# Whole-row cache loads, an earlier window for tile 0's one-hots, and four-token compares for tile 1 in a one-layer hybrid attention and expert step

## The chip, the core and the metric

One core of a Trainium2 chip runs the whole program. The metric is the device time of one execution in microseconds (us), smaller being better. The engines are PE (TensorE), DVE (VectorE), ACT (ScalarE), POOL (GpSimd) and SP (SyncE); SP and POOL issue nearly all transfers, on queues of their own (q1 for SP, q0 for POOL), and sixteen DMA engines serve both.

## What is computed

384 tokens go through one layer: 256 tokens of a new stream (tiles 0 and 1, 128 tokens each) and 8 running streams with 16 new tokens each (tile 2, "sample"), whose caches hold 128 earlier keys and values per stream and branch. All in f32.

```
h = rmsnorm(x);  proj = h @ w_in            # q, k, v of branches A and B, indexer, gates
A: top-k keys per query by the indexer's score, softmax attention over them
B: attention over the chunk's band with a learned bias by distance
x += (sig(gA) * (oA @ w_br_a) + sig(gB) * (oB @ w_br_b)) @ w_out
q = rmsnorm(x) @ w_pq                       # 8 heads; each picks 16 of 16384 experts
a = gelu(u[e] . h) * g                      # u, v: 16384 rows of 1024
x += sum over the 128 picks of a * v[e]
```

For the sample tile, branch A's and B's keys of a stream are its 128 cached rows and its 16 new ones; `cache_a_k`, `cache_a_v`, `cache_b_k`, `cache_b_v` are (8 streams, 128 keys, 8 heads x 64), so one key's row is 512 floats (2 KB) and one pair of heads is 128 of them (512 B).

## The kernel before, in words

**Rows.** Every token has 128 picks (SLOTS) in a tile. The dots with `u` are taken for all three tiles by gathers: row n is a transfer of 128 x 4 KB that POOL issues (L711) into a ring of six buffers (`rows_ring`), DVE multiplies and sums it (L1748) and frees the buffer by `row_used`. There are 384 of these; then 128 gathers of `v` rows follow for the sample tile alone, summed on DVE by L1753.

**Tiles 0 and 1 do without gathers of v.** Their gate values are laid into a dense table per token, 128 x 128 experts (`dense[t]`), and at the end PE multiplies this table with the whole of `peer_v`, in 128 blocks of 128 rows: `product` (L1362), 4 products a block and 442 us of PE in all. SP loads the blocks into four buffers in `ring0` (L602), the first four at once when the sample's queries are done, each later one when `block_used` frees its buffer. `product` reads its weights as `dense[t][:, :, b]`, a stride of 128 floats. It starts when `dense_put` has reached 64.

**The dense table** (`dense_weights` in ACT, PE and DVE) is built in 32 groups (TGROUPS) of four tokens (TOKENS) for each tile. For each token PE multiplies a one-hot of the pick's second key number (`hot2`) with the one-hot of its first one scaled by the gate value (`hot1`), 128 x 128 x 128 (L1347), into one of two PSUM banks, and ACT copies the bank into the arena (`put`, L972). The one-hots are made differently. For tile 0 DVE compares both key numbers of four tokens at once in 16 bits with `places4` (L1727, 1024 elements), and ACT copies the second to `hot2` (L993) and scales the first into `hot1` token by token (L1000). For tile 1 ACT makes `hot2` from the distance |place - key| (L997) and a Relu of 1 minus that (L1004), and DVE makes `hot1` by a compare-and-multiply for each token (L1735). `hot1`, `hot2`, `both` and the banks have two buffers each, and the engines wait for each other through `compared`, `hot1_ready`, `hot2_ready`, `built` and `dense_put`.

**Places.** After the first tile each engine's order of instructions is written out through places. A place is four gathered rows: after every second row DVE issues those steps of its side work (`between`) whose place has come, and POOL, ACT and PE have lists of steps with the same places. A step with place 42.5 stands on DVE behind row 171; it waits for its semaphores at that point of its engine's order, and everything behind it on the engine waits too. `SAMPLE_AT` and the like hold the places of a tile's steps, `QUERY` and `ROUTE` those of the expert choice, and `DENSE` for tile t: the place of the turning of its keys, the place of group 0, and how many groups go to one place (`dense_at`).

**SP's queue** is written out too, and is served in order: weights of 2 MB into two alternating ring slots (L467, each waiting for the last use of its slot), and in between the sample's caches (`cache_load`, L527): for each branch and pair of heads one load of keys and one of values, 512 KB each, in packets of 512 B, double-buffered in `raw` and `vc`. PE's `scores` turns the keys of a pair (L1034), multiplies (L1155, L1162) and signals `pair_scored`; `values` uses the loaded values (L1200, L1206) and signals `pv_done`. DVE lays out the queries for a pair one place ahead of it and waits there for the pair before the last.

Of the kernel before, what the change touches and what calls it, by code (L numbers as in the profile page):

```python
# [8 lines left out]
BF16 = mybir.dt.bfloat16  # L9
U32 = mybir.dt.uint32  # L10
U16 = mybir.dt.uint16
ALU = mybir.AluOpType
# [3 lines left out]
P = 128  # L16
# [61 lines left out]
class Lane:  # L78


    def __init__(self, name, group, t, hT, qT, kT, keys, values, ikT, iqT, oT, merged, merge_tmp, mergedT, gates, h2T,
# [27 lines left out]
                 values_a=[27.5, 28, 28.5, 29.5], heads_b=26.5, score_b=[29.5, 31, 32.5, 33.5], soft_b=36.5,  # L109
                 values_b=[39, 39.5, 40.5, 41], gates=[34, 35, 38, 41], gate_copy=[37.5, 37.5, 38.5, 41.5],  # L110
# [25 lines left out]
DENSE = [(35, 44, 1.8), (64, 64.5, 4)]  # L136
# [16 lines left out]
def build(nc, i, o):  # L153

    with ExitStack() as ctx:
# [82 lines left out]
        raw = part(0, 2048).rearrange("p (s b c) -> p s b c", s=2, b=STREAMS)  # L238
        kT = [chunks(part(2048 + 1024 * n, 1024), PAIRS) for n in range(2)]
        kcT = part(2048, 2048).rearrange("p (s b c) -> p s b c", s=2, b=STREAMS)  # L240
# [4 lines left out]
        vc = part(4096, 2048).rearrange("p (s b c) -> p s b c", s=2, b=STREAMS)  # L245
# [70 lines left out]
        both = part(22528, 1024).bitcast(BF16).rearrange("p (s a k t) -> p s a k t", s=2, a=2, t=TOKENS)  # L316
        places4 = part(23552, 256).bitcast(BF16).rearrange("p (k t) -> p k t", t=TOKENS)
        keys16 = part(23808, 128).bitcast(BF16).rearrange("p (a n) -> p a n", a=2)
# [139 lines left out]
        def _(sp):  # L458
# [54 lines left out]
            def cache_load(what, n):  # L513

                br, hp = divmod(n, PAIRS)
                src = i[f"cache_{'ab'[br]}_{what}"][0].rearrange("b k h d -> k b (h d)")[:, :, hp * P:hp * P + P]
                if n >= 2:

                    b2, hp2 = divmod(n - 2, PAIRS)
                    if what == "k":  # L520
                        sp.wait_ge(to(C, "transposed"), batch(C, "cache", b2, hp2, 1) + 1)
                    elif n < 6:
                        sp.wait_ge(to(C, "pv_done"), b2 * PAIRS + hp2 + 1)
                    else:
                        sp.wait_ge(to(C, "transposed"), batch(C, "cache", 1, hp, 1) + 1)
                dst = raw if what == "k" or n >= 6 else vc
                sp.dma_start(dst[:, n % 2], src).then_inc(S(f"{what}cache_in{n % 2}"), 16)  # L527
# [29 lines left out]
            sp.wait_ge(to(GL, "heads_ready"), 4)  # L557
            cache_load("k", 0)
            cache_load("k", 1)
# [4 lines left out]
            for name in ("out0", "out1"):  # L564
                weights("second", name)

            sp.wait_ge(to(B, "pv_done"), 2 * PAIRS)
            sp.wait_ge(to(C, "index_done"), 1)
            cache_load("v", 0)
            cache_load("v", 1)  # L570
            cache_load("k", 2)
            cache_load("k", 3)
            weights("second", "pq0")
            weights("second", "pq1")
            cache_load("k", 4)
            cache_load("k", 5)
            weights("second", "pq2")
            cache_load("v", 2)
            cache_load("v", 3)
            weights("second", "pq3")  # L580
            cache_load("v", 4)
            cache_load("v", 5)
            cache_load("k", 6)
            weights("sample", "gate0")
            cache_load("k", 7)
            for name in ("gate1", "gate2", "gate3"):
                weights("sample", name)
                if name == "gate1":
                    cache_load("v", 6)
                    cache_load("v", 7)  # L590
# [1217 lines left out]
```

## Time and profile before

| | us |
|---|---|
| three runs | 1306.46, 1313.95, 2206.62; median 1313.95 |
| the profiled execution | 1311.09 |
| its span (first to last instruction) | 1309.3 |
| busy in the span: PE, DVE, POOL, ACT | 1086.3, 952.7, 665.7, 318.5 |
| mean granted clock of PE | 0.907 of full speed |

The DMA moved 460.63 MB in the span. A view of instructions has a line per group: start, duration, engine, source line, operation, written tile, read tiles, count, and in brackets the idle time before it with what ended it. In a row of windows the engines stand in the order PE, PEld (weight loads), DVE, ACT, POOL. A row of a DMA queue gives packets, MB and the share of the sixteen engines' time; a row of a load gives the KB of each and the median us from issue to landing. A share of the DMA is the mean busy share of the sixteen engines; it may exceed 1 a little where packets of two queues overlap in the record.

### The profile page before, as it was taken

Reading aid. Unit: us, or ns where it says so; the run is one execution under the profiler, and the core shown is the slowest. Engines: PE = TensorE matmul, PEld = TensorE weight load, DVE = VectorE, ACT = ScalarE, POOL = GpSimd, SP = SyncE. Lnnn points to the kernel's source line nnn. Section 1 sums busy time; section 2 is a strip of 40 time slices with the busy share of each in tenths; the row PEclk is TensorE's granted clock in tenths of the full one; section 3 lists DMA queues with packets and bytes.
Section 4 is the critical chain, followed back from the end, with each engine's and each line's share of the span. In section 5 each row is a group of like instructions: output and inputs, shape, how many; then the busy total and the mean of one; then the engine's idle time right before and its main releaser. Section 6 shows DMA issues by size and latency. Waiting matters only on the chain.

```text
span 1309.3 us, 12979 instructions
## 1 busy us (share of the span) xinstructions
PE 1086.3 (83%) x4321; PEld 725.8 (55%) x4321; DVE 952.7 (73%) x2063; ACT 318.5 (24%) x844; POOL 665.7 (51%) x570
## 2 busy tenths in 40 slices
PE   6899999897768668564787737799999999999997
PEld 3344673443334567332456736666666666666665
DVE  3621288987699798996887999988966566666666
ACT  1332123232411212031556539920000000000000
POOL 2200058357465665566687565567644554444442
PEclk9999998998979879686887977789999999999999
DMA  9986589859999999999999987789999999999998
GB/s 334 359 304 228 208 307 363 335 204 381 354 372 340 393 331 382 375 382 349 369 375 328 367 314 248 231 309 405 401 410 410 409 410 409 410 409 409 409 409 332
DMA packets 167348, 460.63 MB, mean 352 GB/s; under 512 B 14913, under 2 KB 36849, under 8 KB 167025
## 3 DMA queue, kind: packets, MB, share of 16 engines
q0 software_dynamic: 74784, 271.66, 54.7%
q1 hardware_dynamic: 92496, 188.14, 38.8%
q8 instruction: 34, 0.56, 0.2%
q14 instruction: 34, 0.27, 0.1%
HBM read 453.41 MB, written 6.34 MB: 351 GB/s over the span
## 4 chain that ended last, share of the span: by engine, by line
DMA 39%; PE 25%; DVE 17%; ACT 8%; POOL 4%; SPq 4%; issue 3%; DVEq 0%; ACTq 0%; POOLq 0%
DMA rows_ring<-in_peer_v,expert 16%; DMA rows_ring<-in_peer_u,expert 13%; DVE rows_ring L1748 7%; PE accumA L1062 5%; POOL rows_ring L711 4%; PE accumB L1062 3%; DMA ring<-in_w_in 3%; ACT hot L997 3%; DVE x L1753 2%; PE accumB L1083 2%; PE wide L1310 2%; DMA arena<-in_cache_b_k 2%; PE wide L1222 2%; DMA arena<-in_w_out 2%; ACT arena L744 2%
## 5 line engine op out<-in xcount | busy, mean ns | idle before, releaser
L711 POOL DMA_INDIRECT rows_ring<-in_peer_u,expert x384 | 497.3, 1295 | 335.6 <-DVE dots L1748 240.6
L1748 DVE CUSTOM_DVE_ANT_0 rows_ring<-rows_ring,arena 128x1024 f32<-128x1024 f32 x384 | 459.6, 1224 | 119.3 <-DMA rows_ring<-in_peer_u,expert 116.5
L1362 PE MATMUL wide<-ring,arena 128*128 128x512 f32 x1024 | 441.9, 594 | 0.7 <-issue 0.7
L1362 PEld LDWEIGHTS wide<-ring,arena 128*128 128x128 f32 x1024 | 302.4, 296 | 139.8 <-issue 4.0
L1753 DVE SCALAR_TENSOR_TENSOR x<-rows_ring,dots,x 128x1024 f32<-128x1024 f32 x128 | 164.4, 1285 | 94.3 <-DMA rows_ring<-in_peer_v,expert 93.7
L711 POOL DMA_INDIRECT rows_ring<-in_peer_v,expert x128 | 125.7, 982 | 136.9 <-DVE x L1753 126.5
L1034 PE MATMUL transB<-ident,arena 128*128 128x128 f32 x165 | 31.1, 315 | 45.5 <-ACT arena L744 17.0
L744 ACT ACTIVATE arena<-transB 128x512 f32<-128x512 f32 (+2 forms) x44 | 24.7, 564 | 126.6 <-PE transB L1034 126.6
L1034 PEld LDWEIGHTS transB<-ident,arena 128*128 128x128 f32 x165 | 21.2, 159 | 53.7 <-ACT arena L744 19.6
L1347 PE MATMUL accumA<-arena,hot 128*128 128x128 f32 x128 | 23.0, 337 | 28.6 <-ACT arena L1000 18.4
L1062 PE MATMUL accumA<-ring,arena 128*128 128x512 f32 (+1 forms) x96 | 41.7, 593 | 5.2 <-DMA ring<-in_w_in 3.2
L626 POOL TENSOR_SCALAR ssx<-ssx 128x1 f32<-128x1 f32 x6 | 1.3, 212 | 87.6 <-ACT rows_ring L732 78.8
L1062 PE MATMUL accumA<-arena 128*128 128x512 f32 x80 | 40.8, 670 | 5.4 <-ACT accumA L782 2.7
L1310 PE MATMUL wide<-arena 128*128 128x128 f32 x320 | 41.0, 293 | 0.8 <-ACT arena L744 0.8
L1000 ACT ACTIVATE arena<-arena,turned 128x128 f32<-128x128 bf16 x128 | 41.7, 399 | 0.0
L1310 PEld LDWEIGHTS wide<-arena 128*128 128x128 f32 x320 | 40.6, 210 | 1.0 <-issue 1.0
L997 ACT ACTIVATE hot<-iota,turned 128x128 f32<-128x128 f32 x128 | 40.6, 392 | 0.0
L1347 PEld LDWEIGHTS accumA<-arena,hot 128*128 128x128 f32 x128 | 20.5, 242 | 32.2 <-issue 32.2
L1735 DVE TENSOR_SCALAR gain<-iota,turned 128x128 f32<-128x128 f32 x128 | 35.7, 364 | 3.4 <-PE accumA L1347 3.4
L1347 PE MATMUL transA<-gain,hot 128*128 128x128 f32 x128 | 27.7, 384 | 12.0 <-ACT hot L1004 11.8
L1347 PE MATMUL transA<-arena,hot 128*128 128x128 f32 x128 | 20.5, 310 | 19.1 <-issue 15.2
L1347 PE MATMUL accumA<-gain,hot 128*128 128x128 f32 x128 | 25.2, 358 | 12.7 <-ACT hot L1004 12.7
(297 smaller groups left out, 1410.1 us busy)
## 6 DMA issues: line engine op xcount, KB each, us to landing
ring<-in_peer_v SPq DMA_DIRECT2D x128, 512.0 KB, 6.8
arena<-in_w_in SPq DMA_DIRECT2D x15, 2048.0 KB, 15.7
ring<-in_w_in SPq DMA_DIRECT2D x9, 2048.0 KB
arena<-in_w_pq SPq DMA_DIRECT2D x7, 2048.0 KB, 17.4
ring<-in_w_pq SPq DMA_DIRECT2D x5, 2048.0 KB
arena<-in_w_out SPq DMA_DIRECT2D x4, 2048.0 KB, 14.3
arena<-in_w_br_a SPq DMA_DIRECT2D x3, 2048.0 KB, 13.2
ring<-in_w_br_b SPq DMA_DIRECT2D x3, 2048.0 KB
```

The source lines that it names most:

```text
L711: pool.indirect_dma_start(rowbuf[:, n % ROWS, :], None, u_rows if n < U_ROWS else v_rows, index).then_inc(S(f"rows{n % ROWS}"), 16)
L744: ins = act.activation(dst, src, ACT.Copy)
L997: act.activation(hot2[:, n % 2, j * P:j * P + P], iota[:, :], ACT.Abs, bias=turned[:, 1, tok:tok + 1]).then_inc(S("apart"), 1)
L1000: ins = act.activation(hot1[0][:, g % 2, j * P:j * P + P], both[:, g % 2, 0, :, j], ACT.Copy, scale=turned[:, 2, tok:tok + 1])
L1034: ins = pe.transpose(L.trans[n % count][:, m * P:m * P + P], src, ident[:, :])
L1062: ins = pe.matmul(accum[u % 2][:, 0:GROUPS[g][2]], L.hT[:, c, :], slot_weights(G.name, name)[:, c, :], start=c == 0, stop=c == DC - 1)
L1310: ins = pe.matmul(L.query_banks[k % 2][:, 0:P], slot_weights(L.name, f"pq{q}")[:, c, k * P:k * P + P], L.h2T[:, c, :], start=c == 0, stop= ...
L1347: ins = pe.matmul(built[(g + 1) % 2][:, j * P:j * P + P], hot2[:, n % 2, j * P:j * P + P], hot1[t][:, n % 2, j * P:j * P + P], start=True, ...
L1362: return pe.matmul(wide[:, 2 * t + half, :], dense[t][:, :, b], vblock[:, b % VBLOCKS, half * 512:half * 512 + 512], start=b == 0, stop=b ...
L1735: ins = v.tensor_scalar(hot1[t][:, n % 2, j * P:j * P + P], iota[:, :], turned[:, 0, tok:tok + 1], turned[:, 2, tok:tok + 1], ALU.is_equal ...
L1748: v.tensor_tensor_reduce(row, row, h2[:, t, :], 1.0, 0.0, ALU.mult, ALU.add, dots[:, t, k:k + 1]).then_inc(S("row_used"), 1)
L1753: v.scalar_tensor_tensor(out=x1[:, SAMPLE, :], in0=row, scalar=dots[:, SAMPLE, k:k + 1], in1=x1[:, SAMPLE, :], op0=ALU.mult, op1=ALU.add). ...
```

## The change

- The sample's caches come as whole key rows: one buffer `cached` (8 streams x 512 floats, arena 2048 to 6144) for keys and values of both branches in turn; each of the four caches in four loads of two streams, 512 KB each, in packets of 2 KB, all counted in one semaphore `cache_in`. `kcT` moves to arena 0 to 2048. The first score of a branch, and the first value product, waits for all four loads of its cache.
- The order of SP's queue changes with it, and the sample's places for branch B's scores, softmax, values and two gates.
- Tile 0's one-hots start at place 42.5 with 2.3 groups to a place (44 and 1.8 before). The group of tokens 16 to 31 now waits for the sample's `pv_done`.
- Tile 1's are compared by DVE four tokens at once, as two instructions: the first key in 16 bits into `both`, the second straight into `hot2` in f32, with the four tokens interleaved (`p (k t)`); ACT scales the first into `hot1`. PE reads `hot2` for tile 1 with a stride of four. They run 4.8 groups to a place instead of 4.
- The one-hot buffers of tile 1 lie in `ring0` 2048 to 3456, where blocks 2 and 3 of `peer_v` go: block 2 waits for `built` 64. The two copies of the turned keys on ACT become one.

```diff
-                 values_a=[27.5, 28, 28.5, 29.5], heads_b=26.5, score_b=[29.5, 31, 32.5, 33.5], soft_b=36.5,
-                 values_b=[39, 39.5, 40.5, 41], gates=[34, 35, 38, 41], gate_copy=[37.5, 37.5, 38.5, 41.5],
+                 values_a=[27.5, 28, 28.5, 29.5], heads_b=26.5, score_b=[31.5, 32.5, 33.5, 34.5], soft_b=37,
+                 values_b=[39.5, 40, 40.5, 41], gates=[34, 35, 38.5, 41], gate_copy=[38, 38, 39, 41.5],
...
-DENSE = [(35, 44, 1.8), (64, 64.5, 4)]
+DENSE = [(35, 42.5, 2.3), (64, 64.5, 4.8)]
...
+            def cache_load(n, pairs=range(PAIRS)):
+                src = i["cache_" + ("a_k", "a_v", "b_k", "b_v")[n]][0].rearrange("b k h d -> k b (h d)")
+                for m in pairs:
+                    if n == 0:
+                        sp.wait_ge(*[(to(B, "logits_done"), 2), (to(B, "logits_done"), 2), (to(C, "index_done"), 1),
+                                     (to(B, "pv_done"), 2 * PAIRS)][m])
+                    elif n == 2:
+                        sp.wait_ge(to(C, "pv_done"), PAIRS)
                     else:
+                        sp.wait_ge(to(C, "transposed"), batch(C, "cache", n // 2, PAIRS - 1, 1) + 1)
+                    sp.dma_start(cached[:, 2 * m:2 * m + 2, :], src[:, 2 * m:2 * m + 2, :]).then_inc(S("cache_in"), 16)
...
-            cache_load("k", 0)
-            cache_load("k", 1)
+            cache_load(0, [0, 1])
             weights("second", "br_b")
             sp.wait_ge(to(B, "logits_read"), 2)
             load_bias(bias[:, 1], P, 127, "sample_bias_in")
...
+            cache_load(0, [3])
+            weights("second", "out0")
+            weights("second", "out1")
+            cache_load(0, [2])
             weights("second", "pq0")
             weights("second", "pq1")
...
+            cache_load(1)
             weights("second", "pq2")
...
             weights("second", "pq3")
...
+            cache_load(2)
+            for name in ("gate0", "gate1", "gate2"):
                 weights("sample", name)
...
+            cache_load(3)
+            weights("sample", "gate3")
...
+                elif b == 2:
+                    sp.wait_ge(S("built"), 2 * TGROUPS)
...
-                        pe.wait_ge(S(f"kcache_in{n % 2}"), 16 * (n // 2 + 1))
+                        pe.wait_ge(S("cache_in"), 64 * (2 * br + 1))
...
-                        pe.wait_ge(S(f"vcache_in{n % 2}"), 16 * (n // 2 + 1))
+                        pe.wait_ge(S("cache_in"), 64 * (2 * br + 2))
...
+                    second = hot2[:, n % 2, :].rearrange("p (k t) -> p t k", t=TOKENS) if t else chunks(
+                        hot2[:, n % 2, :], TOKENS)
...
-                        ins = pe.matmul(built[(g + 1) % 2][:, j * P:j * P + P], hot2[:, n % 2, j * P:j * P + P],
+                        ins = pe.matmul(built[(g + 1) % 2][:, j * P:j * P + P], second[:, j, :],
                                         hot1[t][:, n % 2, j * P:j * P + P], start=True, stop=True)
...
-                    for j, tok in enumerate(tokens_of(t, g)):
-                        ins = v.tensor_scalar(hot1[t][:, n % 2, j * P:j * P + P], iota[:, :], turned[:, 0, tok:tok + 1],
-                                              turned[:, 2, tok:tok + 1], ALU.is_equal, ALU.mult)
-                    signal(ins, "hot1_ready1")
+                    signal(v.tensor_tensor(both[:, g % 2, 0], keys16[:, 0, four].unsqueeze(1).to_broadcast(each), places4,
+                                           ALU.is_equal), "compared")
+                    v.wait_ge(S("built"), n - 1)
+                    signal(v.tensor_tensor(hot2[:, n % 2, :].rearrange("p (k t) -> p k t", t=TOKENS),
+                                           keys16[:, 1, four].unsqueeze(1).to_broadcast(each), places4, ALU.is_equal),
+                           "hot2_ready1")
```

## Rows read from the trace of the kernel before

**Rows 1.** The page: GB/s in 40 equal slices of the span

```profile
GB/s 334 359 304 228 208 307 363 335 204 381 354 372 340 393 331 382 375 382 349 369 375 328 367 314 248 231 309 405 401 410 410 409 410 409 410 409 409 409 409 332
```

**Rows 2.** Windows: length, each engine's busy us and instructions, PEclk, DMA share, GB/s

```profile
295.00:784.00 489.00, 331.69 (x2085) 235.23 (x2083) 413.15 (x981) 160.09 (x387) 303.12 (x228) 0.83 0.98 361
783.00:857.00 74.00, 50.87 (x248) 43.55 (x248) 70.64 (x195) 72.66 (x193) 43.21 (x34) 0.73 0.75 241
884.00:1290.00 406.00, 406.00 (x947) 279.43 (x946) 268.66 (x378) 5.28 (x8) 206.36 (x199) 1.00 1.03 408
600.00:716.00 116.00, 75.85 (x313) 52.03 (x312) 90.54 (x151) 56.39 (x142) 80.29 (x62) 0.75 0.96 359
716.00:784.00 68.00, 40.76 (x322) 38.36 (x321) 65.02 (x196) 33.21 (x87) 41.92 (x33) 0.89 0.94 340
```

**Rows 3.** Timeline of PE: branch A's last values, a group of tile 1, the products

```profile
495.03 1.06 PE L1206 MATMUL accumB<-arena 128*64 128x16 f32 x32
...
792.38 2.08 PE L1347 MATMUL transA<-gain,hot 128*128 128x128 f32 x8 [1.15 <-ACT hot L1004]
...
860.21 40.31 PE L1362 MATMUL wide<-ring,arena 128*128 128x512 f32 x89 [0.73 <-issue]
```

**Rows 4.** Timeline of the end: PE's last products, DVE's last sums

```profile
1284.47 17.68 PE L1362 MATMUL wide<-ring,arena 128*128 128x512 f32 x40
...
1295.18 8.23 DVE L1753 SCALAR_TENSOR_TENSOR x<-rows_ring,dots,x 128x1024 f32<-128x1024 f32 x6 [0.80 <-DMA rows_ring<-in_peer_v,expert]
```

**Rows 5.** Windows of L1748 alone: length, DVE's busy us and records, PEclk, DMA, GB/s

```profile
0.00:407.00 407.00, 102.70 (x172) 0.93 0.86 315
0.00:511.00 511.00, 155.88 (x261) 0.92 0.89 323
...
0.00:860.20 860.20, 352.47 (x589) 0.86 0.90 327
```

**Rows 6.** Waits of DVE, 295 to 784 us: us in total, times, longest

```profile
DVE rows_ring L1748 <- DMA rows_ring<-in_peer_u,expert: 57.5, 56, 3.6
```

**Rows 7.** DMA: q1 in 412 to 423, in 427 to 442; a load's landing, whole span

```profile
q1 hardware_dynamic: 1387, 0.70, 22.3%
...
q1 hardware_dynamic: 1203, 2.43, 42.9%
...
arena<-in_cache_b_k SPq DMA_DIRECT2D x4, 512.0 KB, 27.6
```

**Rows 8.** Groups of instructions by form: busy us, mean ns of one, idle before

```profile
L1362 PEld LDWEIGHTS wide<-ring,arena 128*128 128x128 f32 x1024 | 302.4, 296 | 139.8 <-issue 4.0
...
L1727 DVE TENSOR_TENSOR arena<-arena 128x1024 bf16<-128x1024 bf16 x32 | 22.1, 690 | 0.4
...
L1062 PEld LDWEIGHTS accumB<-arena,x 128*128 128x128 f32 x48 | 9.1, 190 | 11.5 <-issue 11.5
...
L1682 DVE TENSOR_TENSOR arena<-arena 128x512 uint16<-128x512 uint16 x10 | 4.2, 421 | 0.0
...
L1612 DVE TENSOR_TENSOR arena<-x,gain 128x512 f32<-128x512 f32 x6 | 4.2, 692 | 0.2
```

**Rows 9.** Timeline of DVE in tile 1's stage: two rows, two groups, a row

```profile
803.32 1.23 DVE L1748 CUSTOM_DVE_ANT_0 rows_ring<-rows_ring,arena 128x1024 f32<-128x1024 f32 x1
...
804.47 2.24 DVE L1735 TENSOR_SCALAR gain<-iota,turned 128x128 f32<-128x128 f32 x8
806.52 1.23 DVE L1748 CUSTOM_DVE_ANT_0 rows_ring<-rows_ring,arena 128x1024 f32<-128x1024 f32 x1
```

**Rows 10.** Timeline of ACT: in a group of tile 0, and in tile 1's stage

```profile
687.07 1.29 ACT L1000 ACTIVATE arena<-arena,turned 128x128 f32<-128x128 bf16 x4
688.26 0.58 ACT L972 ACTIVATE arena<-accumA 128x512 f32<-128x512 f32 x1
...
804.28 1.27 ACT L997 ACTIVATE hot<-iota,turned 128x128 f32<-128x128 f32 x4
...
806.60 1.27 ACT L997 ACTIVATE hot<-iota,turned 128x128 f32<-128x128 f32 x4
```

More of the change, by code:

```diff
@@ L946, in dense_weights @@
                 bank = built[0][:, 0:3 * P].rearrange("p (a n) -> p a n", a=3)
-                act.activation(turned[:, 1, :], bank[:, 1, :], ACT.Copy, scale=-1.0 if t else 1.0).then_inc(
-                    S("turned_copied"), 1)
-                act.activation(turned[:, 0::2, :], bank[:, 0::2, :], ACT.Copy).then_inc(S("turned_copied"), 1)
+                both, _, keys16 = hot_space[t]
+                act.activation(turned[:, :, :], bank, ACT.Copy).then_inc(S("turned_copied"), 1)
                 def put(g):
@@ L1145, in scores @@
                         yield AT["sample"]["score_" + "ab"[br]][hp]
-                        pe.wait_ge(S(f"kcache_in{n % 2}"), 16 * (n // 2 + 1))
+                        pe.wait_ge(S("cache_in"), 64 * (2 * br + 1))
                         for half in range(2):
-                            transposes(C, ("cache", br, hp, half), [raw[:, n % 2, b]
+                            transposes(C, ("cache", br, hp, half), [cached[:, b, hp * P:hp * P + P]
                                                                     for b in range(4 * half, 4 * half + 4)])
@@ L1719, in dense_weights @@
                     n = t * TGROUPS + g
-                    if t == 0:
-                        if g == 0:
-                            v.wait_ge(S("keys16_ready"), 1)
-                        elif g > 1:
-                            v.wait_ge(S("hot1_ready0"), g - 1)
-                        four = slice(tokens_of(0, g)[0], tokens_of(0, g)[0] + TOKENS)
-                        each = [P, 2, P, TOKENS]
-                        signal(v.tensor_tensor(both[:, g % 2], keys16[:, :, four].unsqueeze(2).to_broadcast(each),
-                                               places4.unsqueeze(1).to_broadcast(each), ALU.is_equal), "compared")
-                        continue
@@ new lines, in dense_weights @@
+                    first = tokens_of(t, g)[0]
+                    four, each = slice(first, first + TOKENS), [P, P, TOKENS]
+                    if t == 0:
+                        signal(v.tensor_tensor(both[:, g % 2], keys16[:, :, four].unsqueeze(2).to_broadcast([P, 2] + each[1:]),
+                                               places4.unsqueeze(1).to_broadcast([P, 2] + each[1:]), ALU.is_equal), "compared")
+                        continue
+                    signal(v.tensor_tensor(both[:, g % 2, 0], keys16[:, 0, four].unsqueeze(1).to_broadcast(each), places4,
+                                           ALU.is_equal), "compared")
```

109 lines of the change are left out of this document (34 added, 75 removed).

## The prediction

> **What bounds the kernel now.** I read the page's 40 slices first [rows 1]: the GB/s have holes up to about the tenth slice (the first tile, worked off by PE), lie between 330 and 390 up to the 24th, fall to 248, 231 and 309, and stand at 409 from there to the end. The windows give the same stretches with their engines [rows 2]: in 295 to 784 us the DMA engines at 0.98 and 361 GB/s, DVE busy 413 of 489 us; in 783 to 857 DMA 0.75 and 241 GB/s, with DVE and ACT nearly without a gap; then 1.03 and 408 GB/s with PE busy throughout. I take 1.03 as what a full DMA shows.
>
> The last 450 us have two bounds that lie on each other. PE's products start at 860.21 and end at 1302.1 without a gap [rows 3, 4]; the sums of gathered rows on DVE end at 1303.4 [rows 4], then the stores close the span. For the DMA: at 860.2 rows 0 to 294 of 512 were done (589 records, two each [rows 5]), and four of the 128 blocks are loaded without waiting for PE. So some 217 rows and 124 blocks of 524 KB remain, 341 x 1.28 us (524 KB at 408 GB/s) = 437 us: the transfers end at 1297, the sums some us behind. A change that only starts PE earlier gains nothing; one that saves DMA time or DMA holes gains until PE's chain is met. So I forecast through the DMA and check PE afterwards.
>
> In 295 to 784 neither DVE nor DMA is free: 57.5 of the 76 us that DVE is idle are waits for gathered rows [rows 6]. A place is four rows: by [rows 5] place 21.5 is at 407 us (172/8), 32.6 at 511, 73.6 at 860, so some 8 us each.
>
> **The caches, DMA time.** In 412 to 423 us queue q1 moved 1387 packets, nearly all of 512 B, in 22.3% of 16 engines x 11 us: 28.3 ns each. In 427 to 442, with a weight's 2 KB packets, 1203 took 42.9% of 16 x 15 us: 85.6 ns each [rows 7]. The sixteen loads stay sixteen of 512 KB, but 16384 packets become 4096: 16384 x 28.3/16 = 29.0 us against 4096 x 85.6/16 = 21.9 us, 7.1 us less. Where DVE is the limit this buys nothing. Bounds 0 and 7.1; I take 5.
>
> **The caches, waits.** Added: the first score pair of each branch waits for all 2 MB of keys instead of 512 KB, in PE's order, and so before the outputs, gates and queries behind it. Branch a: the third quarter waits for the index products (laid up to place 19.5) and stands behind out1's 2 MB. 2.6 MB at the rate of 427 to 442 (2.43 MB in 15 us beside gathers [rows 7]) take 16 us; two places up to 21.5 are 16 too, and the index products run a little late: some 3 us of wait. Branch b: its keys may be loaded when values_a has ended, 496.1 now [rows 3]; 2 MB land 13 us later, at 509. Place 31.5 is at about 502, and DVE asks for the first pair's end (some 5 us after the keys) at place 32.5, 511: 3 us late. The ring of six rows covers part of such a stop. Bounds 0 and 22 (see the rivals); I take 2. The value loads and, behind them in SP's queue, pq2, pq3, gate3 and br_a wait for all transposes of the branch; 3.5 and 5 places (28 and 40 us) lie between that and the use, against 13 us of load. I cost it at nothing; if that cover is gone, PE waits for w_pq.
>
> **Tile 0's one-hots.** The same 32 groups, none cheaper, run from place 42.5 to 56.4 instead of 44 to 61.8. A compare keeps DVE 0.61 us (690 ns [rows 8], less the 0.08 by which the next one starts before its end [rows 9]). After place 56.4 5.4 places x 1.8 = 10 compares vanish, 6 us, from a stretch where DVE is busy 65.0 of 68 us and the DMA at 0.94; they go into 600 to 716, DVE 90.5 of 116 us, DMA 0.96 [rows 2], where DVE waits for rows anyway. The DMA's hole in the late stretch is (1.03 - 0.94) x 68 = 6 us. ACT is free half the time there (56.4 of 116). But PE holds a group back during a projection, and at 2.3 groups a place two buffers carry less of that than at 1.8: some compares will wait for ACT, beside waits for rows. Bounds: a gain of 6, a loss of 4; I take a gain of 4.
>
> **Tile 1's one-hots.** Now 32 groups take 784 to 857, 73 us, while 32 rows pass. The pace is ACT's: 2.32 us a group (804.28 to 806.60 [rows 10]), 74 us. DVE stands close beside it: two rows at 1.15 and eight compares in 2.05 us [rows 9], 4.4 of the 4.6 us of a half place. After: ACT loses four distances and the Relu, and gets four scaled copies of tile 0's form, 1.19 us, beside the 0.58 of laying down [rows 10]: 1.77 us, 57 us for 32. DVE gets one compare of 512 with 16-bit output, 0.34 us (421 ns less 0.08), and one that writes f32. No row compares 16-bit into f32 at this size: 0.34 if it goes like L1682, 0.61 if like L1612, which writes f32 (692 ns) [rows 8]. I take 0.61, the row with that output. A half place is then 2 x 1.15 + 2.4 x 0.95 = 4.6 us, and 13.3 of them 61 us. PE has 1.6 us a group (50.87 us/32 [rows 2]), 2.08 in its slower ones [rows 3], the stretch's granted clock being 0.73: 51 to 67 us. Three engines at 57 to 61 with two buffers will wait for each other; bounds 56 and 76 (rivals), I take 66, half way from DVE's sum to where no more is won.
>
> The Trainium skill (VectorE: DVE Perf Modes, "What auto-detection actually checks") says that the engine takes two packed elements a cycle only if every tensor is 16 bits wide. By it the f32 output would leave the second compare at the slow rate, as in the sum above; without it DVE would need 52 us and the stage would be ACT's.
>
> For the DMA this is 7 us shorter, but only 26.7 rows pass in it instead of 32, 2.4 us a row as before. The 5.3 rows left over cost 6.8 us later, and blocks 2 and 3, whose buffers now hold the one-hots, 2.6: 7 - 6.8 - 2.6 = a loss of 2. For PE it is a gain of 7. At 56 us the DMA gains 8, at 76 it loses 12.
>
> **Sum**, against the profiled execution's 1311.09 us (span 1309.3; the three runs' median, 1313.95, is 2.9 above it): -5 + 2 - 4 + 2 = -5, about 1306 us. PE's check: its products start 7 us earlier by the first terms and 7 by the last, at 846, and end at 1288, ten before the last row.
>
> **Rivals.** *Stage at ACT's pace*: both compares fast, or few waits among the buffers; 10 more, and no wait for keys: 1294. For it: ACT sets the pace now, not DVE. Against: DVE has 0.2 us to spare in a half place. *Hidden*: DVE sets the middle, so packets and shift give 2 or 3, which waits eat: 1311. For it: DVE at 96% in 716 to 784. Against: 57.5 us of waits for rows. *Slower: PE's strided weights.* Tile 1's second one-hots now lie four tokens apart, and PE reads its weights from them with a stride. The products read theirs with a stride, at 296 ns a load, where others of the same shape take 190 [rows 8]. Eight loads a group: 0.85 us, and PE goes from 1.6 to 2.4 a group, 76 us for 32, above every other engine; the stage then loses 12 instead of 2: 1316. It decides from 2.1 us a group on. For it: the 296 is uniform over 1024 loads. Against: they stride by 512 B, these by 16, and loads lie under matmuls. *Slower: whole-cache waits.* If keys take 27.6 us, the median of cache_b_k [rows 7], b's land at 524 for 506 and a's some 4 us late: 22 us of PE, with DVE stopped behind its own waits: 1306 - 2 + 22 = 1326. It decides from about 9 us on, the gain of the other terms. Against: those loads had four times the packets.
>
> **How the numbers follow.** Forecast (1298 to 1310) 0.42; ACT's pace (1284 to 1298) 0.16; hidden (1309 to 1313) 0.13; strided weights (1311 to 1322) 0.17; whole-cache waits (1318 to 1340) 0.12. The range 1285 to 1326 leaves out half of the last and a little at the lower end. 2%, about what a measurement of this kernel tells from no change, is 26 us from 1313.95: below 1288 a third of the fast rival and some chance of several gains at once, 0.10; above 1340 only waits beyond those priced, 0.05; 0.85 between.
>
> **What would show it.** Right: packets under 2 KB down by 16384; tile 1's stage 60 to 70 us with ACT no longer full; the DMA at 1.03 to the end and PE done 5 to 15 us before the last row; no compare of tile 0 past place 57. Wrong: PE over 9 us at cache_a_k or cache_b_k with DVE idle behind it; groups on PE above 2.1 us; the f32 compare at 0.42; place 65 no earlier than 784.

## The result, and the profile after

| | us |
|---|---|
| kernel before, median beside the changed one | 1310.2 |
| changed kernel, four runs | 1320.34, 1324.78, 1332.19, 1332.36; median 1328.49 |
| ratio, 95% interval | 1.0155, 1.0108 to 1.0202 |
| the profiled execution of the changed kernel, its span | 1332.19, 1330.4 |

One of the four runs behind the 1310.2 took 2206.62 us, and the ratio leaves it out.

The change costs some 20 us; the prediction was 1306 with a range up to 1326. In the changed kernel the line numbers are smaller: the rows' dots are L1728 (L1748 before), tile 1's products of one-hots L1326 (L1347), the dense product L1341 (L1362), the sums of `v` rows L1733 (L1753), the sample's scores L1139 (L1162), the layout of queries on DVE L1394 (L1415).

First the page's GB/s in 40 slices, beside [rows 1], and the hardware queue's packets, MB and share:

```profile
GB/s 337 345 332 231 201 340 353 259 217 397 406 373 361 353 296 335 331 394 322 360 362 302 379 300 224 200 340 391 403 400 410 409 410 409 409 409 409 410 409 320
...
q1 hardware_dynamic: 80208, 188.14, 37.5%
```

The queue had 92496 packets before: 16384 short ones went and 4096 long ones came, so the loads do what they say. But slices 15, 16, 17 and 19 (466 to 632 us) show 296, 335, 331 and 322, where 331, 382, 375 and 349 stood, and the valley of tile 1's stage is deeper (224 and 200, before 248 and 231). The windows show both, and the stretch of the products behind them, beside [rows 2]:

```profile
500.00:540.00 40.00, 25.91 (x208) 23.11 (x208) 26.00 (x90) 10.16 (x21) 15.35 (x12) 0.83 0.90 342
...
798.00:871.00 73.00, 64.63 (x256) 61.16 (x256) 62.49 (x119) 56.02 (x156) 36.97 (x28) 0.77 0.65 208
870.00:1310.00 440.00, 438.52 (x1020) 300.93 (x1020) 292.41 (x447) 7.37 (x11) 224.45 (x215) 1.00 1.02 404
```

The same 40 us of the kernel before, for the first of them:

```profile
500.00:540.00 40.00, 24.32 (x228) 22.45 (x226) 38.05 (x131) 8.30 (x16) 24.40 (x18) 0.84 1.05 383
```

From 500 to 540 DVE is busy 26 us where it was 38, and its rows go with it. Its waits from 420 to 560 us (total, times, longest) say what it stands still for; after, then before:

```profile
DVE arena L1394 <- PE wide L1139: 16.8, 3, 7.5
DVE rows_ring L1728 <- DMA rows_ring<-in_peer_u,expert: 11.8, 9, 4.2
```

```profile
DVE rows_ring L1748 <- DMA rows_ring<-in_peer_u,expert: 15.1, 14, 3.4
DVE arena L1574 <- PE wide L1162: 1.2, 1, 1.2
```

The three waits for score pairs are new. Row 128 (place 32) starts at 508.3 instead of 506.1, row 144 (place 36) at 554.5 instead of 540.1: 46.2 us between them instead of 34.0. This distance is the reading to go by, as row 128 by itself starts anywhere from 502.8 to 513.2 in the runs in which nothing ahead of it was changed. SP's queue and PE show where they come from; SP issues branch b's keys, PE turns them:

```profile
499.85 1.91 SPq L529 DMA_DIRECT2D arena<-in_cache_b_k  x4
```

```profile
508.77 1.95 PE L1287 MATMUL transA<-arena,ring 128*128 128x128 f32 x16
517.01 1.09 PE L1011 MATMUL transB<-ident,arena 128*128 128x128 f32 x4 [6.29 <-DMA arena<-in_cache_b_k]
...
521.18 3.14 PE L1139 MATMUL wide<-arena 64*128 64x128 f32 x32
524.25 2.05 PE L1287 MATMUL accumA<-arena,ring 128*128 128x128 f32 x16
...
533.87 3.58 PE L1139 MATMUL wide<-arena 64*128 64x128 f32 x32
```

The keys are there 17.2 us after their issue, the first pair's scores end 7.3 us after that, at 524.3, and the second pair's only at 537.4: the second half of a quarter of the queries (L1287) and its router scores stand between them in PE's order, 5.2 us, and the pair itself takes 8. PE's own wait is 6.3 us; DVE's first two are 7.5 and 5.9, each with rows queued behind them.

The second loss is in tile 1's stage. Its first product of one-hots starts at 798.3, its last at 870.6: 72.3 us, where it was 73.6 before (785.5 to 859.1). Of PE's weight loads (minimum/median/maximum ns, first and last start):

```profile
L1326 PEld LDWEIGHTS transA<-arena,hot x128: 186/192/338, 624.8 to 734.0; 128*128 128x128 f32 x128
L1326 PEld LDWEIGHTS accumA<-gain,hot x128: 307/329/332, 798.3 to 868.2; 128*128 128x128 f32 x128
```

The first line is tile 0, two levels by the granted clock; the second is tile 1, strided: 307 to 332 throughout, none short. In the window 798 to 871 PE is now the fullest engine (64.6 of 73 us, 50.9 of 74 in [rows 2]), ACT is not (56.0, before 72.7), and the DMA share is 0.65 instead of 0.75, as fewer rows pass.

The end follows from this by the count that the prediction used:

```profile
0.00:871.00 871.00, 345.42 (x577) 0.87 0.87 319
```

This is the window of L1728 alone. 577 records are 288.5 rows, so 223.5 rows are left, and 126 blocks, as blocks 2 and 3 now wait for the one-hots: 349.5 x 1.28 us = 447 us behind 871, where the products are about to start: 1318. The last sums end 6 us later, as before:

```profile
1307.07 7.21 PE L1341 MATMUL wide<-ring,arena 128*128 128x512 f32 x16 [0.74 <-DMA ring<-in_peer_v]
...
1319.09 5.45 DVE L1733 SCALAR_TENSOR_TENSOR x<-rows_ring,dots,x 128x1024 f32<-128x1024 f32 x4 [0.33 <-DMA rows_ring<-in_peer_v,expert]
```

The count begins 10.8 us later than the one at 860.2 [rows 5], with 6 rows and 2 blocks more still to come, 10.2 us: 21.0, where the spans differ by 21.1.

### The profile page after: what moved, and what is told of

It reads as the page before. It is cut to its first block, busy times and chain, and to the rows that moved or that the text cites. A ratio compares the mean times of both kernels' runs of the same rounds, so it can differ in the third digit from the quotient of the medians.

```text
span 1330.4 us, 12914 instructions
## 1 busy us (share of the span) xinstructions
PE 1094.3 (82%) x4321; PEld 740.4 (56%) x4321; DVE 950.5 (71%) x2000; ACT 303.0 (23%) x811; POOL 661.8 (50%) x570
## 4 chain that ended last, share of the span: by engine, by line
DMA 38%; PE 29%; DVE 19%; issue 4%; POOL 4%; ACT 4%; SPq 1%; DVEq 0%; ACTq 0%; POOLq 0%
DMA rows_ring<-in_peer_v,expert 16%; DMA rows_ring<-in_peer_u,expert 13%; DVE rows_ring L1728 9%; POOL rows_ring L700 4%; DMA ring<-in_w_in 4%; PE accumA L1039 4%; PE transA L1326 3%; PE accumA L1326 3%; PE accumB L1039 2%; PE wide L1199 2%; DVE x L1733 2%; PE wide L1287 2%; PE accumB L1060 2%; PE accumA L1060 2%; ACT arena L733 2%
## 5 line engine op out<-in xcount | busy, mean ns | idle before, releaser
L700 POOL DMA_INDIRECT rows_ring<-in_peer_u,expert x384 | 490.5, 1277 | 357.8 <-DVE dots L1728 265.2
L1728 DVE CUSTOM_DVE_ANT_0 rows_ring<-rows_ring,arena 128x1024 f32<-128x1024 f32 x384 | 459.4, 1223 | 112.8 <-DMA rows_ring<-in_peer_u,expert 109.7
L1341 PE MATMUL wide<-ring,arena 128*128 128x512 f32 x1024 | 441.8, 594 | 1.5 <-DMA ring<-in_peer_v 0.7
L1341 PEld LDWEIGHTS wide<-ring,arena 128*128 128x128 f32 x1024 | 302.6, 296 | 140.2 <-issue 4.4
L1733 DVE SCALAR_TENSOR_TENSOR x<-rows_ring,dots,x 128x1024 f32<-128x1024 f32 x128 | 164.4, 1285 | 89.0 <-DMA rows_ring<-in_peer_v,expert 87.8
L700 POOL DMA_INDIRECT rows_ring<-in_peer_v,expert x128 | 128.6, 1005 | 130.8 <-DVE x L1733 116.9
L1287 PE MATMUL wide<-arena 128*128 128x128 f32 x320 | 40.6, 292 | 5.1 <-DMA arena<-in_w_pq 4.4
L982 ACT ACTIVATE gain<-ring,turned 128x128 f32<-128x128 bf16 x128 | 41.8, 399 | 8.0 <-DVE ring L1712 8.0
L1287 PEld LDWEIGHTS wide<-arena 128*128 128x128 f32 x320 | 40.0, 208 | 5.6 <-DMA arena<-in_w_pq 4.5
L1039 PE MATMUL accumA<-arena 128*128 128x512 f32 x80 | 37.0, 617 | 6.0 <-DMA arena<-in_w_in 3.3
L1326 PE MATMUL transA<-gain,hot 128*128 128x128 f32 x128 | 33.7, 423 | 5.9 <-issue 4.6
L1326 PE MATMUL accumA<-arena,hot 128*128 128x128 f32 x128 | 24.1, 348 | 17.4 <-issue 10.4
L1326 PE MATMUL accumA<-gain,hot 128*128 128x128 f32 x128 | 33.4, 423 | 5.9 <-DVE hot L1715 3.7
L1039 PEld LDWEIGHTS accumA<-ring,arena 128*128 128x128 f32 x96 | 20.5, 219 | 31.2 <-issue 18.8
L1326 PEld LDWEIGHTS transA<-gain,hot 128*128 128x128 f32 x128 | 31.2, 328 | 8.2 <-DVE hot L1715 6.1
L1326 PEld LDWEIGHTS accumA<-gain,hot 128*128 128x128 f32 x128 | 31.3, 328 | 7.2 <-DVE hot L1715 6.1
```

Of the source, the lines that this page charges most:

```text
L700: pool.indirect_dma_start(rowbuf[:, n % ROWS, :], None, u_rows if n < U_ROWS else v_rows, index).then_inc(S(f"rows{n % ROWS}"), 16)
L982: ins = act.activation(hot1[t][:, n % 2, j * P:j * P + P], both[:, g % 2, 0, :, j], ACT.Copy, scale=turned[:, 2, tok:tok + 1])
L1039: ins = pe.matmul(accum[u % 2][:, 0:GROUPS[g][2]], L.hT[:, c, :], slot_weights(G.name, name)[:, c, :], start=c == 0, stop=c == DC - 1)
L1287: ins = pe.matmul(L.query_banks[k % 2][:, 0:P], slot_weights(L.name, f"pq{q}")[:, c, k * P:k * P + P], L.h2T[:, c, :], start=c == 0, stop= ...
L1326: ins = pe.matmul(built[(g + 1) % 2][:, j * P:j * P + P], second[:, j, :], hot1[t][:, n % 2, j * P:j * P + P], start=True, stop=True)
L1341: return pe.matmul(wide[:, 2 * t + half, :], dense[t][:, :, b], vblock[:, b % VBLOCKS, half * 512:half * 512 + 512], start=b == 0, stop=b ...
```

## The experiments

Each ratio is to the kernel before on the same chip, with its 95% interval.

### The parts by themselves

e1_caches is the kernel before with the caches' part; e2_tile1 with tile 1's part at 4.8 groups to a place; e3_tile0 with tile 0's two numbers; e4_tile1_at4 with tile 1's part at the old 4.

```diff
 # e2_tile1, beside tile 1's new compares
-DENSE = [(35, 44, 1.8), (64, 64.5, 4)]
+DENSE = [(35, 44, 1.8), (64, 64.5, 4.8)]
 # e3_tile0, alone
-DENSE = [(35, 44, 1.8), (64, 64.5, 4)]
+DENSE = [(35, 42.5, 2.3), (64, 64.5, 4)]
```

> The kernel before with the cache part of the change alone (whole key rows, its SP order, its sample places). Theory: whole-cache waits make the first 12 of the 21 us; place 64 comes 10 to 15 us later than before, DVE waits 15 us or so for PE's sample scores, the tile 1 stage stays at 73 us with 32 rows, and the time is 10 to 15 us above before. Rival, the caches are harmless and the one-hots make all of it: place 64 within 3 us, time within 3 us.

> The kernel before with the tile 1 part alone (four tokens at once, 4.8 groups to a place, blocks 2 and 3 later). Theory: PE at its lower clock level, 2.2 to 2.3 us a group, sets the stage; it stays at 72 to 76 us while 5.3 fewer rows pass, and the time is 8 to 11 us above before. Rival, all from the caches: stage 60 to 66 us, time within 3 us of before.

> The kernel before with tile 0 at place 42.5 and 2.3 groups to a place alone. Prediction's term: 4 us faster. Theory after the result: within 3 us of before, since the rows between place 43 and 64 took as long in the changed kernel. Rival, compares crowd ACT and PE: 4 us or more slower.

> The same as the tile 1 part alone, but at the old 4 groups to a place. Theory (PE sets the stage at 2.2 to 2.3 us a group): the stage stays at 72 to 74 us, now with 32 rows, and the time is 0 to 4 us above before. Rival, the form of the compares itself is slow and not the packing: 8 us or more above, as at 4.8.

| | ratio | interval |
|---|---|---|
| e1_caches | 1.0081 | 1.0052 to 1.0110 |
| e2_tile1 | 1.0077 | 1.0048 to 1.0106 |
| e3_tile0 | 1.0026 | 0.9998 to 1.0054 |
| e4_tile1_at4 | 1.0012 | 0.9987 to 1.0037 |

The first three together are 1.0185, the whole change 1.0155: caches and tile 1 carry it, half each, about 10 us. In e4 the stage is as long as in e2 (71.6 and 72.1 us from the first product to the last), and 34 rows start in it, 28 in e2 (32 in the kernel before): the difference, 0.0065 or 8.5 us, give or take 5 by the two intervals, is what it costs to pack the same groups closer when the stage doesn't get shorter. The prediction had 6.8 us for it.

Tile 0's shift moves work without gaining any. Two windows of e3_tile0, beside [rows 2]:

```profile
600.00:716.00 116.00, 82.91 (x366) 60.22 (x366) 92.86 (x153) 75.31 (x195) 74.00 (x58) 0.78 0.92 348
716.00:784.00 68.00, 36.70 (x269) 35.00 (x269) 63.73 (x194) 16.39 (x42) 42.64 (x34) 0.79 0.97 361
```

The late stretch goes from 0.94 to 0.97, and the one that takes the compares from 0.96 to 0.92: by shares 2.0 us are won, of the 6 that the forecast had for the late hole, and 4.6 lost. What holds the transfers back there was not tested.

### The keys' waits

e7_caches_late is e1 with branch b's scores and softmax 1.5 places later and its values one. e8_caches_short is e1 with three of its four caches cut by pairs of heads again, under the waits of e1.

```diff
 # e7_caches_late
-heads_b=26.5, score_b=[31.5, 32.5, 33.5, 34.5], soft_b=37,
-values_b=[39.5, 40, 40.5, 41],
+heads_b=26.5, score_b=[33, 34, 35, 36], soft_b=38.5,
+values_b=[40.5, 41, 41.5, 42],
 # e8_caches_short, where n > 0
-sp.dma_start(cached[:, 2 * m:2 * m + 2, :], src[:, 2 * m:2 * m + 2, :])
+sp.dma_start(cached[:, :, m * P:m * P + P], src[:, :, m * P:m * P + P])
```

> The kernel before with the caches' part alone, branch b's scores 1.5 places later than the change has them (33, 34, 35, 36), its softmax at 38.5 and its values at 40.5 to 42. Theory, the whole-cache waits: with the scores due where the change put them VectorE stood 12 us at the first score pairs, since keys that may only be loaded when values_a has ended land 14 to 17 us later. One and a half places, some 12 us, take most of that: VectorE's wait for score pairs falls under 4 us, and the ratio from 1.0081 to 0.998 to 1.003. Rival, the loads themselves or their order in SP's queue cost the time (weights behind the whole cache): the waits vanish and the ratio stays at 1.006 to 1.010.

> The kernel before with the caches' part alone, but three of the four cache loads (values of a, keys and values of b) are cut by head pair again, so that they come in 512 B pieces, with the waits of the change as they are. 12288 short packets take the place of 3072 of 2 KB. Theory, the packets' size is worth little here: at most 12288 x 28.3/16 - 3072 x 85.6/16 = 5.3 us, of which the waits for keys hide or show a part: ratio to the kernel before 1.006 to 1.013, where long rows gave 1.0081. Rival, the long rows are the gain that the waits hide: 1.012 to 1.016. Rival, the long packets are what costs (they crowd the gathered rows): 1.000 to 1.004.

e7: 0.9983 (0.9966 to 1.0001), 2 us under the kernel before. The same loads stand in the same order in the queue, only scores, softmax and values come later: the rival of loads and order falls. The waits of DVE from 420 to 560 us:

```profile
DVE rows_ring L1727 <- DMA rows_ring<-in_peer_u,expert: 14.7, 15, 3.9
DVE arena L1394 <- PE wide L1141: 2.7, 1, 2.7
```

e8: 1.0095 (1.0063 to 1.0127), not to be told from e1 by time; the rival that long packets crowd the rows falls, that of a hidden gain isn't quite excluded. In its profile the keys come 22.3 us after their issue and DVE waits 19.7 us for score pairs, 12.1 in e1. From row 128 to row 144 it takes 52.4 us, in e1 44.9, and in e7 34.1, as in the kernel before. So whole rows by themselves are no loss; the loss is that their scores were placed too early.

### The stride in tile 1

The second one-hots of four tokens lie with tokens innermost, so PE strides by 16 B when it reads one token's. e6_tile1_side (tile 1's part alone, 4.8) and e5_after_side (the whole change) let DVE write with a stride instead, of 512 B, so that PE's weights lie side by side. e10_tile1_swapped and e11_tile1_at4_swapped make them the moving side of PE's products and the ones scaled by ACT the weights. e13_tile1_by_token and e14_tile1_at4_by_token compare in f32 with one token's places behind the other's in memory, and nothing strides.

```diff
 # e5, e6: DVE
-hot2[:, n % 2, :].rearrange("p (k t) -> p k t", t=TOKENS)
+hot2[:, n % 2, :].rearrange("p (t k) -> p k t", t=TOKENS)
 # e10, e11: PE, t = 1 (the two compares exchange their keys)
-pe.matmul(..., second[:, j, :], hot1[t][:, n % 2, j * P:j * P + P], ...)
+pe.matmul(..., hot1[t][:, n % 2, j * P:j * P + P], second[:, j, :], ...)
 # e13, e14: DVE; PE reads chunks(hot2[:, n % 2, :], TOKENS)
-keys16[:, 1, four].unsqueeze(1).to_broadcast(each), places4, ALU.is_equal
+turned[:, 1, four].unsqueeze(2).to_broadcast([P, TOKENS, P]),
+iota[:, :].unsqueeze(1).to_broadcast([P, TOKENS, P]), ALU.is_equal
```

> The whole change, but VectorE writes tile 1's second one-hots token by token (its output then strides, TensorE's weights lie side by side); the same values are computed. Theory, strided weights: in the run after, the 256 weight loads of tile 1's stage took 307 to 332 ns whatever the granted clock, where before they took 186 to 192 or 333 to 338. Side by side they come down to those two levels, a group on TensorE takes 1.2 to 2.1 us, the stage is set by VectorE at some 61 to 66 us for 32 groups instead of 73, and the time falls by 6 to 10 us against the changed kernel, to some 1318 to 1322 (ratio to the kernel before 1.005 to 1.011). Rival, low clock: loads stay near 330 ns, groups at 2.1 us or more, the stage at 73 us, ratio 1.013 to 1.018. Second rival, the strided output is slow on VectorE: its second compare goes from 687 ns to over 800 and the stage stays at 70 us or more.

> The kernel before with tile 1's part alone at 4.8 groups to a place, and the second one-hots written token by token, so that TensorE reads its weights side by side. Beside the same part with strided weights (ratio 1.0077, stage 73 us). Theory, strided weights: stage 61 to 66 us, 7 to 12 us shorter, ratio 0.998 to 1.002. Rival, the rows packed into fewer places cost more than the stage can give: stage shorter but ratio still 1.005 or more. Rival, low clock: nothing changes, 1.0077.

> The kernel before with tile 1's part alone at 4.8 groups to a place, and the two sides of its products exchanged: the second one-hots go by ScalarE, which lays them side by side with the gain, and are the weights; the first ones, strided, are the moving side. The same tables come out. Theory, only weight loads pay for the stride: loads come back to 186 to 192 or 333 to 338 ns, VectorE's second compare stays at 0.69 us, a group on TensorE takes 1.2 to 2.1 us; VectorE's sum for half a place is 2 x 1.15 + 2.4 x 0.95 = 4.6 us, the stage 61 to 66 us instead of 73, ratio 0.998 to 1.003 (1.0077 with strided weights). Rival, a strided moving side costs TensorE as much: matmuls over 400 ns at either level, stage 70 us or more, ratio 1.005 or more.

> As the exchanged form of tile 1, at 4 groups to a place, so that 32 rows pass in the stage as before. Theory: half a place is 2 x 1.15 + 2 x 0.95 = 4.2 us on VectorE and two groups on TensorE, 2.4 to 4.2 us: the stage takes 67 to 71 us instead of 73, 3 to 6 us less, against 2.6 us for blocks 2 and 3: ratio 0.996 to 1.001 (1.0012 with strided weights). Rival, a strided moving side costs as much: 1.000 to 1.003, stage 72 us. It also tells what the packing alone costs: at 4.8 the ratio is above this one by 0.002 or more if rows that don't pass in the stage cost time later.

> The kernel before with tile 1's part alone at 4.8 groups to a place; the second one-hots are compared in f32, four tokens at once but one token behind the other in memory, so that nothing strides. Theory: the second compare stays at some 0.69 us (f32 output, as before), loads and matmuls come down to their two levels (186 to 192 or 333 to 338, 274 or 421 ns and up), and VectorE's 4.6 us for half a place set the stage: 61 to 66 us instead of 72, ratio 0.998 to 1.003. Rival, the keys read with a stride of 0 cost VectorE as the strided write did (over 0.9 us): stage 70 us or more, 1.005 to 1.008. Rival, rows that don't pass in the stage cost all that a shorter stage gives: stage 61 to 66 us and ratio 1.003 or more.

> The same at 4 groups to a place. Theory: 4.2 us of VectorE for half a place, stage 67 to 70 us instead of 73 with 32 rows in it, less 2.6 us for blocks 2 and 3: ratio 0.996 to 1.000. Rival, TensorE's groups at the lower clock (2.05 us, 4.1 for half a place) and the waits between three engines keep the stage at 72 us: 1.000 to 1.003.

| | ratio | interval | stage, us |
|---|---|---|---|
| e5_after_side | 1.0150 | 1.0119 to 1.0181 | 71.4 |
| e6_tile1_side | 1.0057 | 1.0037 to 1.0078 | 73.3 |
| e10_tile1_swapped | 1.0068 | 1.0044 to 1.0092 | 71.2 |
| e11_tile1_at4_swapped | 1.0021 | 0.9993 to 1.0050 | 70.6 |
| e13_tile1_by_token | 1.0022 | 0.9989 to 1.0055 | 66.1 |
| e14_tile1_at4_by_token | 1.0009 | 0.9984 to 1.0034 | 67.9 |

That the loads are slow by the stride and not by a low clock is seen in e4, in the one of its seven windows of 10 us with the granted clock at 1.00 (2.4 GHz), and in the groups of PE in it:

```profile
848.00:858.00 10.00, 8.66 (x36) 8.15 (x35) 1.00 0.73 229
```

```profile
848.56 2.03 PE L1347 MATMUL accumA<-gain,hot 128*128 128x128 f32 x8
851.39 2.11 PE L1347 MATMUL transA<-gain,hot 128*128 128x128 f32 x8 [0.80 <-issue]
```

A group takes 2.03 to 2.11 us at full clock, which is what an unstrided one takes in its slower form (2.08 [rows 3]) and nearly twice what it takes at the high one (1.13 in e13, 816.28). In e6 PE's loads come back to their two levels, but DVE's strided write takes 1.044 us where it took 0.685 in the changed kernel, and DVE becomes the limit, as the second rival of e5 had it:

```profile
L1346 PEld LDWEIGHTS accumA<-gain,hot x128: 186/333/338, 781.8 to 853.4; 128*128 128x128 f32 x128
...
L1735 DVE TENSOR_TENSOR hot<-ring x32: 1028/1044/1087, 780.2 to 852.3; 128x512 f32<-128x512 bf16 x32
```

In e10 the loads are short again, but the moving side pays: no matmul under 405 ns, where 272 to 275 is the high level elsewhere:

```profile
L1349 PEld LDWEIGHTS accumA<-hot,gain x128: 186/209/338, 786.4 to 855.2; 128*128 128x128 f32 x128
...
L1349 PE MATMUL accumA<-hot,gain x128: 405/405/553, 786.4 to 855.4; 128*128 128x128 f32 x128
```

Only e13 and e14 have none of the three prices, and e13's stage is the forecast one, 66.1 us. Its second compare, its loads, and the window of the stage (busy us of PE, PEld, DVE, ACT, POOL):

```profile
L1735 DVE TENSOR_TENSOR hot<-turned,iota x32: 679/682/694, 780.9 to 845.6; 128x512 f32<-128x512 f32 x32
...
L1346 PEld LDWEIGHTS accumA<-gain,hot x128: 186/192/338, 782.4 to 846.7; 128*128 128x128 f32 x128
...
782.00:850.00 68.00, 47.19 (x257) 42.41 (x258) 63.03 (x121) 55.68 (x160) 37.48 (x29) 0.79 0.68 223
```

The time is then that of the kernel before within its interval, both at 4.8 and at 4; at 4.8 it is 0.0055, 7 us, under e2. That fits the sum, in which some 7 us of a shorter stage are paid for by rows and blocks that come later; e14 should have shown a gain of 3 us and showed none that can be told.

### The parts put together again

e9_both_undone is the whole change with e7's places and 4 groups to a place. e12_late_at4_swapped is e7 with e11, e15_late_at4_by_token e7 with e14. e16_all_late_by_token is the whole change (tile 0 from 42.5, 4.8) with e7's places and e13's compare; e17_tile0_later and e18_tile0_later_at4 are e16 with tile 0 from place 43.5, at 4.8 and at 4.

```diff
 # e17, beside e16
-DENSE = [(35, 42.5, 2.3), (64, 64.5, 4.8)]
+DENSE = [(35, 43.5, 2.3), (64, 64.5, 4.8)]
```

> The whole change with two numbers of it undone: branch b's scores, softmax and values 1.5 places later, and tile 1 at 4 groups to a place as before, not 4.8. Theory: the loss is the sum of two parts, keys that come too late for VectorE (0.8%) and a stage of tile 1 that stays as long with fewer rows in it (0.8%), and nothing else in the change weighs. With both undone the ratio is that of the three parts that are left, 0.998 x 1.001 x 1.003, so 0.999 to 1.005. Rival, the parts act on each other (tile 0's earlier compares meet the waits for keys): 1.007 to 1.012.

> The version that the runs so far point to: caches in whole rows with branch b's scores 1.5 places later, tile 0 as before, tile 1 compared four tokens at once at 4 groups to a place with the sides of its products exchanged. Theory, the parts add up: 0.998 x 0.998, so ratio 0.992 to 0.999, some 1300 to 1308 us. Rival, what the caches' part gains ahead of tile 1's stage is taken back behind it, as TensorE's products set the end: 0.999 to 1.003.

> The best version by the runs so far: caches in whole rows with branch b's scores 1.5 places later, tile 0 as before, tile 1 at 4 groups to a place with nothing strided. Theory, the parts add up: 0.998 x 0.998, ratio 0.993 to 0.998. Rival, the caches' gain is lost in the stage behind it: 0.998 to 1.002.

> The whole change (tile 0 from 42.5, tile 1 at 4.8) with its two faults removed: branch b's scores 1.5 places later, nothing strided in tile 1. It is the case that the prediction forecast, 1306 of 1311.09, ratio 0.996. Theory, the rest of the prediction's sum holds: stage 61 to 66 us, ratio 0.995 to 1.003. Rival, at 4.8 the rows left over and tile 0's shift still lose: 1.004 to 1.008.

> The whole change with branch b's scores 1.5 places later, tile 1's second one-hots token by token, and tile 0 from place 43.5 instead of 42.5, at 2.3 groups to a place. Theory: the 12.5 us for which VectorE waited at place 42 are the rest of the loss; one place, some 8 us, takes most of it, and the ratio goes from 1.0054 to 0.996 to 1.001, which is the prediction's case (0.996). Rival, tile 0's pace or the 4.8 groups lose by themselves: the wait is under 4 us and the ratio 1.003 or more.

> The same with tile 1 at 4 groups to a place. Theory: within 0.002 of the run at 4.8, as a stage of 69 us with 32 rows and one of 67 with 27 are worth about the same once the stage can be shortened: 0.995 to 1.000. Rival, rows that don't pass cost time: at least 0.003 below the run at 4.8.

| | ratio | interval |
|---|---|---|
| e9_both_undone | 1.0035 | 1.0010 to 1.0061 |
| e12_late_at4_swapped | 0.9985 | 0.9956 to 1.0014 |
| e15_late_at4_by_token | 0.9972 | 0.9945 to 0.9999 |
| e16_all_late_by_token | 1.0054 | 1.0031 to 1.0077 |
| e17_tile0_later | 0.9984 | 0.9960 to 1.0007 |
| e18_tile0_later_at4 | 0.9964 | 0.9939 to 0.9989 |

e9 came as expected. e12 and e15 lie in their expected ranges, but their intervals reach into those of their rivals, so whether the gains of the parts add up stays open. e16 is above what was expected by more than e9 would explain, and its trace says why. The later values of branch b end at place 42, where tile 0's first step now stands on DVE; that step waits for the last turned probabilities, which PE takes up only behind a product of the gate. DVE and PE in e16:

```profile
612.29 0.43 DVE L1697 CAST arena<-iota 128x512 bf16<-128x512 f32 x1 [12.53 <-PE transB L1011]
```

```profile
599.40 9.81 PE L1060 MATMUL accumA<-ring,x 128*128 128x512 f32 x16
609.05 0.60 PE L1011 MATMUL transB<-ident,arena 128*128 128x128 f32 x4
...
611.60 0.66 PE L1011 MATMUL transB<-ident,arena 128*128 128x128 f32 x4
```

This conflict came from the experiment's own places (in e9 it is 11.7 us); one place later for tile 0 it is 5.4 and the ratio 0.9984, with the prediction (1306 for 1311.09, 0.996) at the lower edge of its interval. The rival of e17, that tile 0's pace or the 4.8 groups lose by themselves, falls. In the changed kernel a small form of it is there too: 6.1 us of DVE at tile 0's first compare, for ACT's copy of the keys, which stands on ACT behind the same product of the gate; in e3 alone that compare waits 2.2 us. e18 is the best version, 4.7 us under the kernel before; against e17 and e15 its lead is within the intervals.

## Why the prediction was wrong

**What bounds the kernel** stood: the end is the DMA's, and rows and blocks left at the products' start times 1.28 us give it, in the changed kernel to the same 6 us as before, and in all twenty traces the last sums end 3.8 to 7.5 us behind that count.

**The caches, DMA time** (5 of at most 7.1 us gained): its size stays open. e7 gains 2.2 us (interval 0 to 4.5) with 2.7 us of waits for score pairs still in its profile, 4.9 together; e8, with three caches in short packets again, is 1.8 us above e1, with 6 to either side.

**The caches, waits** (2 us taken, 22 as the bound): this step failed. e1 lies 0.0098, 12.8 us, above e7, and DVE's waits for score pairs are 12.1 us in the one profile and 2.7 in the other. The rival of whole-cache waits had the right mechanism, though it put 22 us of wait on PE: in the changed kernel PE waited 5.0 us for branch a's keys and 6.3 for branch b's, less than the 9 named as the sign, and DVE 16.8 us behind it. Three things in the step were short. The keys took 17.2 us instead of 13, as the step gave them the queue's whole rate: from 500 to 517 us q1 moved 3.02 MB, at a rate above the step's, but only 2.1 of them were keys. The first pair's scores came 7.3 us behind the keys instead of 5. And only the first pair was priced, while the second is late too, as half a quarter of the queries lies between them on PE. The ring of six rows was named as a cover; rows fall back by 12.2 us between place 32 and 36, so it covered little.

**Tile 0** (a gain of 4): it didn't come. The step that failed is that its compares would cost nothing in 600 to 716 us, where DVE waits for rows anyway: the DMA lost more there than it won later, and alone the part is at 1.0026, not told from nothing. Beside later values of branch b a wait of 12 us sits at its first step.

**Tile 1** (a loss of 2, stage 66 us): the step that failed is PE's pace of 1.6 us a group, taken from unstrided products. With the stride PE is busy 2.02 us a group in the changed kernel (64.63/32), and with its waits for the other engines a group takes 2.26 in e2, 72.1 us for 32, where the rival of strided weights was to decide from 2.1 on. That rival's 2.4 and 76 us were a little high, and its 12 us of loss stand against 10 measured. The arguments against it did not hold: loads that stride by 16 B take a mean of 328 ns, as the products [rows 8], which stride by 512 B, take 296, and they don't lie hidden under the matmuls, as a group takes 2.03 us at full clock instead of 1.13. The rest of the term stood: the second compare takes 0.685 us, as its f32 output let expect, and the one with 16-bit output 0.418. With that the rule of the Trainium skill that the prediction cites (VectorE: DVE Perf Modes, "What auto-detection actually checks") agrees. ACT is no longer full; and with the stride gone the stage is 66.1 us, and the part's time can't be told from the kernel before, with the summed loss of 2 inside its interval.

A rule that bears on this was not weighed. The Trainium skill (Advanced Engine Details and Errata, "SBUF Cachelines") gives lines of 16 bytes and asks for at least two hits on a line to absorb the latency of an access. Four f32 apart, as 128 f32 apart, every element lies on a line of its own, so by the rule all three ways of striding lose, and they do: 328 for 192 ns, 405 for 274, 1044 for 685.

**The range** held one of two rivals at a time. Both came: on the forecast's -5 us the caches add 13.6 (10.6 lost alone, where 3 was to be won), tile 1 adds 8 (10 lost alone for 2), and tile 0's 4 were not won, together 21 above the kernel before, where the ratio gives 20. The median, 1328, lies beyond the price of either rival, 1316 and 1326, and beyond the range. That it comes so near to 1326 is luck: the 22 us of waits in that price weren't there, and tile 1 made up for them. The rivals concerned different stretches, so nothing kept them apart; both together were a case of their own, and it had no place in the range.

## What to carry to other kernels

A layout that makes one engine's instructions cheaper is paid for by every later reader or writer that strides in it, so price the operand on each engine before packing the work closer, and look for a form (here the f32 compare in memory order) in which nobody strides. When a load is made coarser, its consumers' due times have to move by the longer landing, for each consumer in the engine's order and not only for the first, and then whatever stood behind them has to be checked as well. Rivals that sit in different stretches can both be true: add them.

## What the runs showed of the hardware

A stride costs about half as much again or more on three paths: at 16 B, weight loads take 307 to 332 ns at either level of the clock (without it 186 to 192 at the high level and 333 to 338 at the low one, so that the stride costs nothing there) and a moving side of 128 columns 405 ns (272 to 275); at 512 B, DVE's f32 write of 512 elements takes 1.044 us (0.685). A compare in f32 whose keys are read with a stride of 0 pays nothing (0.682).

Short packets hold SP's queue, too. Four loads of 512 KB in 512 B pieces keep it 11.4 us, in 2 KB pieces 1.9 (branch b's keys in e8_caches_short, below, and in the changed kernel, above). The hold varies: branch b's values kept it 19.9 and 6.3 us in the same two runs. The row of branch b's keys in e8_caches_short:

```profile
498.58 11.38 SPq L524 DMA_DIRECT2D arena<-in_cache_b_k  x4
```
